# Weight queue order from the 26th expert on, and the signal and norm at the end of a decoder layer

### What is the reference?

```python
def expert_block(args):
    xb, e = args
    gu = xb @ w_gate_up[e] + b_gate_up[e]          # 1024 -> 2048
    gate = jnp.minimum(gu[..., :D_FF], SWIGLU_LIMIT)
    up = jnp.clip(gu[..., D_FF:], -SWIGLU_LIMIT, SWIGLU_LIMIT)
    act = (up + 1.0) * (gate * jax.nn.sigmoid(gate * SWIGLU_ALPHA))
    return act @ w_down[e] + b_down[e]             # 1024 -> 1024
...
def rms_norm(x, g):
    y = x * lax.rsqrt(jnp.mean(x * x, axis=-1, keepdims=True) + RMS_EPS)
    return y * g
```

### What was edited?

In SyncE's queue the loop that loads the next gate and up weights ahead of an expert's down weights ends one turn (two experts) sooner, and the straight code that loads the down weights first takes five experts in place of three. The overflow count is loaded into registers between the two loops on TensorE, ScalarE and VectorE, not after them. TensorE's last signal comes from a transpose in place of a float32 matmul. VectorE multiplies the sums by the norm weight as each square is done, into a buffer of its own (`yg`), and scales that by the inverse root afterwards, where one operation did both before.

```diff
+        yg = part(wring, 6144, 8192, r="p (t n) -> p t n", t=TC)
...
-            with sp.Fori(0, PAIRS - 3, 1) as i:
+            with sp.Fori(0, PAIRS - 4, 1) as i:
                 for c in (1, 2):
                     reload_gate_up(2 * i + (c + 2), i, c + 2)
                     reload_down(2 * i + c, i, c)
-            for e in range(NE - 5, NE - 2):
+            for e in range(NE - 7, NE - 2):
                 reload_down(e, 0, e)
                 reload_gate_up(e + 2, 0, e + 2)
...
             biases_and_list()
+            extra = pe.value_load(lst_i[0:1, 32:33], min_val=0, max_val=MAX_EXTRA)
             with pe.Fori(MIDDLE, PAIRS - 1, 1) as i:
...
             scatter(PAIRS - 1, 1)
-            extra = pe.value_load(lst_i[0:1, 32:33], min_val=0, max_val=MAX_EXTRA)
             with pe.If(extra > 0):
...
-            mm(ps[0][:, 0:1], ones, ones[:, 0:1], start=True, stop=True).then_inc(fin_ps, 1)
+            tr(ps[0][:, 0:P], ident, ident).then_inc(fin_ps, 1)
...
                 for n in range(2):
-                    last = fn(xn[:, t, 512 * n:512 * (n + 1)], ps[4 + 2 * n + t][:, :], ACT.Square,
-                              accum_out=nrm[:, 4 + t, n:n + 1])
-                last.then_inc(fsum, 1)
+                    fn(xn[:, t, 512 * n:512 * (n + 1)], ps[4 + 2 * n + t][:, :], ACT.Square,
+                       accum_out=nrm[:, 4 + t, n:n + 1]).then_inc(fsum, 1)
...
             for t in range(TC):
-                dve.wait_ge(fsum, t + 1)
-                v.tensor_tensor(rst[:, 4, t:t + 1], nrm[:, 4 + t, 0:1], nrm[:, 4 + t, 1:2], ALU.add).then_inc(fadd, 1)
+                for n in range(2):
+                    dve.wait_ge(fsum, 2 * t + n + 1)
+                    if n == 1:
+                        v.tensor_tensor(rst[:, 4, t:t + 1], nrm[:, 4 + t, 0:1], nrm[:, 4 + t, 1:2],
+                                        ALU.add).then_inc(fadd, 1)
+                    v.tensor_tensor(yg[:, t, 512 * n:512 * (n + 1)], ps[4 + 2 * n + t][:, :],
+                                    g_fin[:, 512 * n:512 * (n + 1)], ALU.mult)
                 dve.wait_ge(stdf, t + 1)
                 v.reciprocal(rst[:, 5, t:t + 1], rst[:, 4, t:t + 1])
                 dve.drain()
                 for n in range(2):
-                    v.scalar_tensor_tensor(out=h[:, t, 512 * n:512 * (n + 1)], in0=ps[4 + 2 * n + t][:, :],
-                                           scalar=rst[:, 5, t:t + 1], in1=g_fin[:, 512 * n:512 * (n + 1)],
-                                           op0=ALU.mult, op1=ALU.mult).then_inc(o_ok, 1)
+                    v.tensor_scalar(h[:, t, 512 * n:512 * (n + 1)], yg[:, t, 512 * n:512 * (n + 1)],
+                                    rst[:, 5, t:t + 1], None, ALU.mult).then_inc(o_ok, 1)
```

More of the change, by code:

```diff
@@ L1197, in _ @@
             fn(scatT[0:NE, :], ps[2][0:NE, 0:SEQ], ACT.Copy).then_inc(gT_ok, 1)
+            act_.wait_ge(lst_ok, 1)
+            extra = act_.value_load(lst_i[0:1, 32:33], min_val=0, max_val=MAX_EXTRA)
             with act_.Fori(MIDDLE, PAIRS - 1, 1) as i:
@@ L1203, in _ @@
             down_out(PAIRS - 1, 1)
-            act_.wait_ge(lst_ok, 1)
-            extra = act_.value_load(lst_i[0:1, 32:33], min_val=0, max_val=MAX_EXTRA)
             with act_.If(extra > 0):
@@ L1611, in _ @@
             overflow_list()
+            dve.wait_ge(lst_ok, 1)
+            extra = dve.value_load(lst_i[0:1, 32:33], min_val=0, max_val=MAX_EXTRA)
             with dve.Fori(MIDDLE, PAIRS - 1, 1) as i:
@@ L1615, in _ @@
             regular(PAIRS - 1, 1, False)
-            extra = dve.value_load(lst_i[0:1, 32:33], min_val=0, max_val=MAX_EXTRA)
             with dve.If(extra > 0):
```

### Where does the old version spend its time?

How to read it: one execution, slowest core, us unless ns; L and a number is a source line. 1 busy time by engine, 2 the same in 40 slices (tenths; PEclk the granted TensorE clock), 3 DMA queues, 4 the chain that set the end, 5 groups by cost and what they waited for, 6 DMA issues and landing times.

```text
span 1305.9 us, 15255 instructions
## 1 busy us (share of the span) xinstructions
PE 1202.3 (92%) x6094; PEld 625.1 (48%) x6094; DVE 386.2 (30%) x742; ACT 249.3 (19%) x394; POOL 18.8 (1%) x33
## 2 busy tenths in 40 slices
PE   6999998989899999899999988899999988899995
PEld 5998775868744343333333333334433333333431
DVE  5885577441431211112211111121211111112112
ACT  6553225342321111001101010001101010001102
POOL 1000210000000000000000000000000000000000
PEclk9999999989999999999999999989999999999998
DMA  8455113372789999999999999999999999999993
GB/s 309 163 194 193 65 65 129 129 310 77 274 355 418 428 428 427 431 428 428 430 428 429 429 427 431 428 427 429 427 429 428 429 429 428 429 393 424 432 425 136
DMA packets 55076, 454.26 MB, mean 348 GB/s; under 512 B 6332, under 2 KB 6500, under 8 KB 30468
## 3 DMA queue, kind: packets, MB, share of 16 engines
q1 hardware_dynamic: 54864, 453.74, 83.8%
q10 hardware_dynamic: 180, 0.07, 0.0%
HBM read 452.74 MB, written 1.05 MB: 347 GB/s over the span
## 4 chain that ended last, share of the span: by engine, by line
PE 55%; DMA 39%; DVE 3%; issue 1%; ACT 1%; DVEq 0%; SPq 0%; ACTq 0%
DMA ring<-in_moe_w_down 39%; PE ps L811 13%; PE ps L840 12%; PE ps L532 3%; PE ps L533 3%; PE ps L534 3%; PE ps L623 2%; PE ps L547 2%; PE ps L548 2%; PE ps L549 2%; PE ps L784 2%; PE ps L850 1%; PE ps L627 1%; PE ps L520 1%; PE ps L608 1%
## 5 line engine op out<-in xcount | busy, mean ns | idle before, releaser
L840 PE MATMUL ps<-ring,wring 128*64 128x512 f32 x1024 | 231.0, 597 | 55.4 <-DMA ring<-in_moe_w_down 54.2
L811 PE MATMUL ps<-ring,wring 128*64 128x512 f32 x1024 | 223.3, 594 | 0.0
L840 PEld LDWEIGHTS ps<-ring,wring 128*64 128x64 f32 x1024 | 69.6, 137 | 204.3 <-issue 119.1
L928 ACT ACTIVATE wring<-ps 128x512 f32<-128x512 f32 (+1 forms) x105 | 52.9, 520 | 531.1 <-PE ps L811 436.3
L1543 DVE COPY wring<-ps 128x512 f32<-128x512 f32 x32 | 22.1, 692 | 405.7 <-PE ps L811 405.7
L811 PEld LDWEIGHTS ps<-ring,wring 128*64 128x64 f32 x1024 | 72.0, 137 | 139.7 <-issue 139.7
L1551 DVE TENSOR_TENSOR wring<-ps,bguT 128x512 f32<-128x512 f32 x64 | 44.0, 688 | 310.7 <-PE ps L822 310.7
L811 PE MATMUL ps<-mid,wring 128*64 128x512 f32 x512 | 117.5, 613 | 4.3 <-DVE wring L1557 2.5
L811 PEld LDWEIGHTS ps<-mid,wring 128*64 128x64 f32 x512 | 37.7, 141 | 73.8 <-issue 73.8
L928 ACT ACTIVATE ysb<-ps 128x512 f32<-128x512 f32 x32 | 19.1, 598 | 266.2 <-PE ps L840 266.2
L784 PEld LDWEIGHTS ps<-wring 128*128 128x128 f32 x480 | 55.8, 191 | 23.5 <-issue 23.5
(11 more groups left out here) (256 smaller groups left out, 1268.8 us busy)
## 6 DMA issues: line engine op xcount, KB each, us to landing
ring<-in_moe_w_gate_up SPq DMA_DIRECT2D x64, 2048.0 KB, 22.1
ring<-in_moe_w_down SPq DMA_DIRECT2D x64, 2048.0 KB, 25.5
mid<-in_moe_w_gate_up SPq DMA_DIRECT2D x32, 2048.0 KB, 23.2
wring<-in_moe_w_gate_up SPq DMA_DIRECT2D x16, 2048.0 KB, 26.1
hs<-in_moe_w_gate_up SPq DMA_DIRECT2D x16, 2048.0 KB, 27.6
wring<-in_ssd_w_in SPq DMA_DIRECT2D x10, 2048.0 KB, 8.4
wring<-in_xa_w_kv SPq DMA_DIRECT2D x4, 2048.0 KB, 8.3
wring<-in_ssd_w_out SPq DMA_DIRECT2D x4, 2048.0 KB, 7.7
```

The costliest lines, as they stand in the source:

```text
L811: last = mm(ps[a][SLOTS * half:SLOTS * (half + 1), :], xs[:, m, c % 2, :], w[:, kk, c0:c0 + 512], start=s + kk == 0, stop=s + kk == GP)
L840: last = mm(ps[D_BANK][SLOTS * half:SLOTS * (half + 1), :], act[:, k, :], w[:, kk, 512 * half:512 * (half + 1)], start=k == 0, stop=k == K ...
L928: return nc.scalar.activation(out_, in_, func, **kw)
```

### How fast was the old version?

| | us |
|---|---|
| median of 3 runs (1308.54 to 1309.11) | 1308.97 |
| the profiled execution | 1307.91 |
| its span in the trace | 1305.9 |
| TensorE busy | 1202.3 (92%) |
| VectorE busy | 386.2 (30%) |
| ScalarE busy | 249.3 (19%) |
| chain that ended last: TensorE / DMA | 55% / 39% of the span |

### What did the forecast say?

The prediction took the last experts as bound by both TensorE and DMA at 428 GB/s, with the gain at the end: 3.0 + 0.5 - 0.55 = about 2.9 us less, giving 1306.1 us, 8 times in 10 between 1304.6 and 1309.2.

### Did it help?

The kernel needs nearly the same time, 0.34% less.

The changed kernel takes 0.9966 of the time before (95% interval 0.9957 to 0.9974): medians of 1305.37 against 1309.68 us over eleven executions each. By the ratio that is 4.5 us less, and by its interval 3.4 to 5.6 us. The profiled execution's span is 1302.2 us, against 1305.9. (One execution of the changed kernel took 4363.77 us, which no trace here explains; it counts in the median, which is 1305.1 without it, and not in the ratio.)

The account below looks back on a forecast made before the run.

Parts of the forecast that it names:

- A second gap of 2.7 us and a pass go: At the signal after the last scatter: a one-instruction transpose removes the second gap and the pass ahead, about 3.0 us less.
- The way it named to the other side: At the signal: the second gap belongs to the first instructions after the jump and stays; about 1309.2 us, no separate chance.
- The count's load leaves the first gap: After the last scatter: moving the overflow count's load saves 0.5 us; most of the gap, the far jump, stays.
- The queue order is worth nothing: At the last experts: TensorE arrives earlier but waits longer for expert 30's down weights, landing about 1273.7 us; nothing counted.
- The norm loses 0.55 us: At the final norm: VectorE's separate products and scalings take 4.48 us in place of 2.82, ending 0.55 us later.
- The sum: Whole kernel: 3.0 for the signal + 0.5 for the count - 0.55 for the norm = about 2.9 us less.

### Why was the prediction right where it was, and where it missed?

The main cause of the measured outcome (1305.37 against 1309.68 us) is a wait for code that went away. Before, TensorE waited twice after the last scatter: 2.71 us at the jump over the overflow code, and 2.73 us in the middle of the float32 matmul that signals the sums. A transpose has one pass, and that pass lies ahead of the place where code had to be fetched again; so the second wait went, with a pass. With the transpose alone the kernel took 0.9973 of the time before. The cause is not the matmul: with eight transposes added as dead code in the branch that is not taken, and the matmul kept, it took 0.9968, and the trace shows both passes back to back. Of the first wait, 0.91 us went with the load of the overflow count; that the 1.80 us left are a wait for code too is argued from the packet of code ahead of them, and no run took them away.

- *A second gap of 2.7 us and a pass go, some 3.0 us.* Right in size: 3.04 us between the two traces. The prediction gave no cause for the gap, only that one instruction in place of two would not meet it. It held because the first stretch of code happened to end between the two passes. The prediction did not know that, and so far it was lucky; what a transpose meets with the code laid otherwise, no run shows. The way it named to the other side, that the gap belongs to the first instructions after the jump, whatever they are, did not come. (By its own terms that way ends at 1309.0 us and not at 1309.2: the 0.5 us of the count less the 0.55 of the norm, from 1308.97.) The Trainium skill, page "Runtime: NRT & Kernel Launch", section "Instruction fetch mechanics", says that code comes in blocks by DMA, that prefetch is sequential, and that a taken branch to a target outside of what is loaded stalls on a fetch. This case's trace agrees with that at the branch: of the 2.71 us there, 1.80 stay without the count's load. The same section of the Trainium skill calls the cost of passing from a block to the next mostly hidden. Right behind the jump it was not: it was 2.73 us.
- *The count's load leaves the first gap, 0.5 us.* The mechanism was right and the term too small: the load alone, moved, made the two gaps 0.93 us shorter (0.91 in the whole change). The sum held the load for a smaller part of the first gap than it is; it is a third of it.
- *The queue order is worth nothing, because TensorE arrives earlier and waits longer at the same landing.* Right: with the queue order alone the kernel took 0.9997 of the time. The second half of expert 30's down weights was there at 1273.60 us after the change and at 1273.79 before, as the transfers ran at 428 GB/s up to there and their bubble was only moved (1.23 MB missing before, 1.26 MB after).
- *The norm loses 0.55 us.* This step failed. VectorE's part became 0.15 us shorter (5.63 to 5.48 us). The step laid its operations end to end by their durations, 0.69 us for a product, but in the trace a product behind another operation costs the chain 0.60 us, and the small sum between two products 0.07 in place of 0.15: an operation starts before the one ahead of it has ended. Seven such overlaps of 0.07 to 0.09 us make 0.59 us in the changed kernel, most of the 0.70 by which the step was off. Nor does the 0.55 follow from the durations that the step named: they add 1.66 us of work (4.48 in place of 2.82), of which 0.28 are left if the first product of each of the two token tiles is hidden. The Trainium skill, page "VectorE: DVE Perf Modes", section "Two Vector instructions with no wait between them", has only some instructions, held ones, wait until all earlier ones have finished. By that rule the rest may overlap, and the trace agrees: a product starts at 1297.09 us, while the scalings ahead of it end at 1297.18. What the step did not have was the store: the last one ends 0.32 us later after VectorE than before, so the norm's part of the change ended 0.17 us later in all. The two scalings that release the last two stores now follow each other at 0.44 us (half of 0.88), where it was 0.70 us before (half of 1.41); that they then get in each other's way is argued and not shown.
- *The sum.* It was 2.9 us; the spans differ by 3.7 and the timed ratio gives 4.5 (3.4 to 5.6). Between the traces, what was missing is 0.4 us at the count and 0.4 at the norm.

### What carries over to other kernels?

A gap in front of an instruction that waits for nothing, after a branch over much code, can be a wait for code, and there can be a second one a few instructions later. Look at the instruction packets in the DMA view, and move the code by dead instructions to test it; what follows the branch on the critical path should be as short as it can be, one instruction if that does. Here the second gap of 2.73 us went either way. Taking waits away ahead of a transfer that lands at a fixed time gives nothing: ask first what sets that landing. Add up VectorE operations in a row by their starts in the trace, not by their durations (0.60 us against 0.69 for a product here).

### What did the runs show of the hardware?

Eight transposes that never run made the kernel 4.2 us faster (2.6 to 5.6), about as much as the whole change with its 4.5: the place of a few instructions in the code can be worth that much. The packet of the next block of code came 0.57 to 0.60 us after the first instruction behind the branch had started; where the next instruction needed it, as in the kernel before, that one waited 2.73 us.

TensorE's clock fell where the queue order made TensorE wait. After 2.58 us of idle time the changed kernel's windows show (stretch, length, busy time of PE, PEld, DVE, ACT and POOL, granted clock, DMA share, GB/s):

```profile
1268.80:1272.20 3.40, 3.40 (x9) 1.09 (x11) 0.00 (x0) 0.00 (x0) 0.00 (x0) 0.51 1.01 429
1272.20:1277.00 4.80, 4.80 (x26) 1.68 (x22) 0.00 (x0) 0.00 (x0) 0.00 (x0) 1.00 1.01 430
```

The granted clock was 0.51, the lower of its two levels (1.2 GHz), in the first stretch, and full (2.4 GHz) in the next. With the queue order alone it was 0.53 there; before, with no such wait, it was 1.00. The 32 matmuls of the down product took 8.72 us in place of 7.17. It cost little: the second half of these matmuls needs weights that were there only at 1273.60 us, and at 1273.79 before.
